# Five places of a long single-core kernel where the order of work is changed

**Trace summary.** The page is one execution under the profiler, slowest core; times in us unless marked ns, Lnnn a source line. Parts: engine busy times, 40 slices in busy tenths (PEclk is TensorE's granted clock), DMA queues, the critical chain, the costliest instruction groups (busy, mean ns, idle before and its releaser), DMA issues.

```text
span 986.9 us, 12385 instructions
## 1 busy us (share of the span) xinstructions
PE 968.8 (98%) x4798; PEld 776.7 (79%) x4798; DVE 576.6 (58%) x851; ACT 494.9 (50%) x686; POOL 5.7 (1%) x13
## 2 busy tenths in 40 slices
PE   8999999999999999999999999999999999999996
PEld 6877888888878877788888888877778788888885
DVE  5554766555355455666655437588774675546434
ACT  6654644434344664644444337556675454445332
POOL 0000000000000000000000001000000000000000
PEclk9999999999999999999999999999999999999998
DMA  8715555555445420554555549433324455545551
GB/s 348 226 56 180 185 196 185 176 196 182 172 169 192 152 83 9 209 210 170 177 206 192 183 164 350 162 139 117 121 94 156 142 195 188 170 170 195 204 177 43
DMA packets 25924, 168.76 MB, mean 171 GB/s; under 512 B 2792, under 2 KB 3798, under 8 KB 6679
## 3 DMA queue, kind: packets, MB, share of 16 engines
q1 hardware_dynamic: 24647, 163.57, 46.6%
q0 software_dynamic: 1232, 4.57, 1.2%
HBM read 167.05 MB, written 1.08 MB: 170 GB/s over the span
## 4 chain that ended last, share of the span: by engine, by line
PE 92%; DVE 3%; ACT 2%; DMA 1%; issue 1%; SPq 0%; ACTq 0%; DVEq 0%
PE ps L1438 78%; PE ps L1554 1%; PE ps L2097 1%; PE ps L1771 1%; PE ps L2108 1%; DVE w_both L872 1%; DMA x_sb<-in_x 1%; PE ps L2127 1%; PE ps L2196 1%; PE ps L1834 1%; ACT w_both L412 1%; PE ps L1663 1%; PE ps L1654 1%; PE ps L1514 1%; PE ps L1626 1%
## 5 line engine op out<-in xcount | busy, mean ns | idle before, releaser
L872 DVE TENSOR_TENSOR w_both<-raw,w_both 128x2048 fp32r<-128x2048 f32 x150 | 342.1, 2286 | 205.9 <-ACT w_both L412 205.9
L1438 PE MATMUL ps<-w_both,a_hi 128*128 128x512 f32 (+1 forms) x1536 | 414.8, 392 | 3.6 <-DVE m_lo L910 1.9
L412 ACT ACTIVATE w_both<-raw 128x2048 fp32r<-128x2048 f32 x150 | 286.4, 1916 | 184.3 <-DMA raw<-in_down 43.6
L1438 PEld LDWEIGHTS ps<-w_both,a_hi 128*128 128x128 f32 x1536 | 281.1, 188 | 64.6 <-issue 10.5
L1438 PE MATMUL ps<-w_both,a_lo 128*128 128x512 f32 (+1 forms) x768 | 235.2, 387 | 0.0
L1438 PEld LDWEIGHTS ps<-w_both,a_lo 128*128 128x128 f32 x768 | 143.6, 188 | 30.3
L1438 PE MATMUL ps<-w_both,h_hi 128*128 128x512 f32 x576 | 158.4, 396 | 0.0
L1438 PEld LDWEIGHTS ps<-w_both,h_hi 128*128 128x128 f32 x576 | 107.5, 188 | 25.7
L1438 PE MATMUL ps<-w_both,h_lo 128*128 128x512 f32 x288 | 90.5, 395 | 0.0
L1438 PE MATMUL ps<-w_both,m_hi 128*128 128x512 f32 x256 | 71.4, 401 | 0.0
L587 ACT ACTIVATE mlp_a<-ps,tiny 128x256 f32<-128x256 f32 x44 | 18.5, 471 | 98.5 <-PE ps L1438 98.5
(11 more groups left out here) (241 smaller groups left out, 686.6 us busy)
## 6 DMA issues: line engine op xcount, KB each, us to landing
raw<-in_a_gu SPq DMA_DIRECT2D x22, 1024.0 KB, 4.8
raw<-in_b_gu SPq DMA_DIRECT2D x22, 1024.0 KB, 4.8
raw<-in_up SPq DMA_DIRECT2D x16, 1024.0 KB, 4.8
raw<-in_down SPq DMA_DIRECT2D x16, 1024.0 KB, 4.8
raw<-in_a_down SPq DMA_DIRECT2D x11, 1024.0 KB, 4.8
raw<-in_b_down SPq DMA_DIRECT2D x11, 1024.0 KB, 4.8
raw<-in_front SPq DMA_DIRECT2D x8, 1024.0 KB, 4.9
raw<-in_gates SPq DMA_DIRECT2D x8, 1024.0 KB, 4.8
```

What stands on the lines that cost most here:

```text
L412: A_(ring(w_hi, us)[:, 0:n], ring(raw, us)[:, 0:n], ACT.Copy).then_inc(s_hi, 1)
L872: V.tensor_tensor(ring(w_lo, us)[:, 0:n], ring(raw, us)[:, 0:n], ring(w_hi, us)[:, 0:n].bitcast(fp32), ALU.subtract).then_inc(s_lo, 1)
L1438: ins = MM(ps[:, b + T, 0:wd], chT(parts[ap_], c, T), wp[wp_][:, off:off + wd], start=(c == first and pn == 0), stop=(c == last and pn == 2))
```

**Starting point.**

| what | value |
|---|---|
| median of 3 runs | 988.96 us (988.57 to 989.46) |
| the profiled execution | 988.66 us, span of its trace 986.9 us |
| TensorE (PE) busy | 968.8 us, 98% of the span |
| weight load into TensorE (PEld) | 776.7 us, 79% |
| VectorE (DVE), ScalarE (ACT) busy | 576.6 us (58%), 494.9 us (50%) |
| granted TensorE clock, mean | 0.997 |
| one weight split on ACT (L412), on DVE (L872) | 1916 ns, 2286 ns |
| one transposed chunk on ACT (L437), on DVE (L910) | 476 ns, 477 ns |
| one load of a unit by DMA, issue to landing | 4.8 us |

**Task.**

```python
# between the first and the second layer: two norms of the same x, with different gammas
kv = rmsnorm(x, kv_norm) @ w_kv                     # shared keys and values, width 1536
proj = rmsnorm(x, norm_mix) @ w_q                   # queries, width 1024
...
# the end of the second layer's mixer
x = x + jnp.concatenate([sb_out, mem_out], axis=-1) @ w_out
...
# the third layer: one wide projection of the normed x (its first 2048 columns are "front")
# and, at its end, two branches gated and summed, then an output product
x = x + (ga * (o_a @ w_branch_a) + gb * (o_b @ w_branch_b)) @ w_out_2
```

**Change tried.**

1. Between the first and the second layer, the transposed x is written with one gamma (the keys' norm) inside `enter_norm`; the rows with the queries' gamma are written later, by ScalarE after the first block of keys has been emptied, by VectorE after the split of the fourth key unit. The queries' product and the transposes that reuse the PSUM banks wait on a new semaphore for them, `s_qnl`; the queries' `wide_job` gets a `need` that waits before each of its pieces.
2. In the second mixer, `out_piece(4)` goes ahead of the first `mem_values`.
3. There too, the left half's last unit, `out_columns(3, 0)`, goes ahead of `out_columns(2, 1)`, and the first right-hand unit is cut in two around the second `mem_values`.
4. In the third layer's projection, `split_hi` of unit 4 goes ahead of a table load and of the first block's emptying.
5. `wide_job("branch_a", ...)` is written out: both units' left half first, then both units' right half.

```diff
@@ -176,6 +176,7 @@
         s_tabp, s_tab, s_tabd, s_strip = sem("table_product"), sem("table_copied"), sem("table_stored"), sem("strips_loaded")
         s_gamT, s_gam = sem("gamma_transposed"), sem("gamma_copied")
         s_ssq, s_rst, s_half, s_sig = sem("squares_summed"), sem("rms_inverted"), sem("half_multiplied"), sem("gates_ready")
+        s_qnh, s_qnl = sem("query_rows_hi"), sem("query_rows_lo")
         s_tp, s_nhi, s_nlo = sem("normed_transposed"), sem("normed_hi"), sem("normed_lo")
         s_dve, s_act = sem("dve_chain"), sem("act_chain")
         s_gfin, s_tin, s_sbc = sem("final_gamma_loaded"), sem("table_inputs_loaded"), sem("sb_consts_loaded")
@@ -610,7 +611,17 @@
             split_hi(U0["a_down"] + 10)
 
 
-            enter_norm("b_mix", "a_down", "b_mix", [(GCOL["kv_norm"], a_hi), (GCOL["b_norm_mix"], m_hi)], "kv")
+            enter_norm("b_mix", "a_down", "b_mix", [(GCOL["kv_norm"], a_hi)], "kv")
+
+            def query_rows_hi():
+
+                for c in range(KC):
+                    if c % 2 == 0:
+                        act.wait_ge(s_nlo, 4 * SET["b_mix"] + c // 2 + 1)
+                    g = GCOL["b_norm_mix"] + c
+                    ins = A_(ch(m_hi, c), bank(4 + c // 2, S * (c % 2), S * (c % 2) + S), ACT.Copy, scale=gam[:, g:g + 1])
+                    if c % 2:
+                        ins.then_inc(s_qnh, 1)
             for b in range(3):
                 if b:
                     split_hi(U0["kv"] + 2 * b + 2)
@@ -618,6 +629,8 @@
                     split_hi(U0["kv"] + 2 * b + 3)
                 act.wait_ge(s_mm, U0["kv"] + 2 * b + 2)
                 empty_group(G0["kv"] + b, both(kvB, 2 * SB, 512 * b), "b_mix")
+                if b == 0:
+                    query_rows_hi()
             split_hi(U0["q"] + 1)
             rest("q", 4)
             for r in range(4):
@@ -688,6 +701,7 @@
             act.wait_ge(s_fin, 1)
             squares("mix2", x_sb, 0)
             squares("mix2", x_sb, 1)
+            split_hi(U0["front"] + 4)
             act.preload_act_table(ACT.Exp)
 
             def front_block(job, b, done, col, n=512):
@@ -713,7 +727,6 @@
                 A_(x2(n, 0), x2_tokens(n), ACT.Copy).then_inc(s_x2h, 1)
             f0 = U0["front"]
             front_block("front", 0, f0 + 2, 512 * FRONT_BLOCKS[0])
-            split_hi(f0 + 4)
             split_hi(f0 + 5)
             front_block("front", 1, f0 + 4, 512 * FRONT_BLOCKS[1])
             split_hi(U0["cmp_k"])
@@ -1083,9 +1096,17 @@
             rest("a_down", 11)
 
 
-            enter_norm("b_mix", "a_down", 11, "b_mix", [(GCOL["kv_norm"], a_hi, a_lo), (GCOL["b_norm_mix"], m_hi, m_lo)],
-                       "kv")
-            for j in range(3, 6):
+            enter_norm("b_mix", "a_down", 11, "b_mix", [(GCOL["kv_norm"], a_hi, a_lo)], "kv")
+            split_lo(U0["kv"] + 3)
+            for c in range(KC):
+                if c % 2 == 0:
+                    dve.wait_ge(s_qnh, c // 2 + 1)
+                g = GCOL["b_norm_mix"] + c
+                ins = V.scalar_tensor_tensor(ch(m_lo, c), bank(4 + c // 2, S * (c % 2), S * (c % 2) + S), gam[:, g:g + 1],
+                                             ch(m_hi, c).bitcast(fp32), ALU.mult, ALU.subtract)
+                if c % 2:
+                    ins.then_inc(s_qnl, 1)
+            for j in range(4, 6):
                 split_lo(U0["kv"] + j)
             presplit("q")
             rest("q", 4)
@@ -1796,6 +1817,8 @@
             def b_round(r, after):
                 def call():
                     pe.wait_ge(s_gact, after)
+                    if r < 4:
+                        pe.wait_ge(s_qnl, r + 1)
                     t, c0 = B_ROUNDS[r]
                     two_chunks(4 + (r if r < 4 else r % 2), lambda c, T: srcs[t](c0 + c, T))
                 return call
@@ -1805,7 +1828,7 @@
                 pe.wait_ge(s_qkc, 6)
                 b_round(4, q_left)()
                 b_round(5, q_left)()
-            wide_job("q", 4, MH, before={0: {1: b_round(0, keys_in), 3: b_round(1, keys_in)},
+            wide_job("q", 4, MH, need=lambda c: pe.wait_ge(s_qnl, c // 2 + 1), before={0: {1: b_round(0, keys_in), 3: b_round(1, keys_in)},
                                          1: {0: b_round(2, keys_in), 2: b_round(3, keys_in)}}, tail=first_queries)
 
             def sb_scores(p):
@@ -1893,18 +1916,20 @@
             out_piece(2)
             mem_transposes("mem_b", 0)
             out_piece(3)
+            out_piece(4)
             mem_values("mem_b", 1, 0)
-            out_piece(4)
             mem_transposes("mem_b", 1)
             out_piece(5)
-            mem_values("mem_b", 1, 1)
             group_free(G0["b_out"] + 1)
             pe.wait_ge(s_olo, O0["mem_b"])
-            for j in range(3):
-                out_columns(j, 1).then_inc(s_mm, 1)
+            out_columns(0, 1, (0,))
+            mem_values("mem_b", 1, 1)
+            out_columns(0, 1, (1,)).then_inc(s_mm, 1)
+            out_columns(1, 1).then_inc(s_mm, 1)
             pe.wait_ge(s_lo, U0["b_out"] + 4)
             pe.wait_ge(s_olo, O0["nsa"])
             out_columns(3, 0).then_inc(s_half, 1)
+            out_columns(2, 1).then_inc(s_mm, 1)
             out_columns(3, 1, (0,))
             x_flips("b_out", 0)()
             out_columns(3, 1, (1,)).then_inc(s_mm, 1)
@@ -2169,7 +2194,20 @@
                     pe.wait_ge(s_mx, nb + 1)
                     flips(lambda T: tok(gates, 2 * D, T), (2 * nb, 2 * nb + 1))
                 return call
-            wide_job("branch_a", 2, MH, tail=mix_flips(0))
+            def a_columns(j, nb, ks=(0, 1)):
+
+                return mult_pieces(U0["branch_a"] + j, [(2 * j + k, 2 * PAIR[G0["branch_a"] + nb], 512, D * k + 512 * nb)
+                                                        for k in ks], MH, 0, 3)
+            group_free(G0["branch_a"])
+            pe.wait_ge(s_lo, U0["branch_a"] + 1)
+            a_columns(0, 0)
+            pe.wait_ge(s_lo, U0["branch_a"] + 2)
+            a_columns(1, 0).then_inc(s_half, 1)
+            group_free(G0["branch_a"] + 1)
+            a_columns(0, 1).then_inc(s_mm, 1)
+            a_columns(1, 1, (0,))
+            mix_flips(0)()
+            a_columns(1, 1, (1,)).then_inc(s_mm, 1)
             wide_job("out2", 4, AH, before={0: {2: mix_flips(1)}}, need=normed("branches"), tail=x_flips("out2", 0))
             up_need = normed("mlp2")
```

**Predicted.** The prediction took TensorE to bound the kernel, so closing its idle time counts: 988.96 - 4.8 for five waits + 0.6 for the queries' new waits = 984.8 us. It predicted 984.7 us, range 983.3 to 986.3.

**Effect.** The kernel needs nearly the same time, 0.23% less.

With the change the kernel takes 987.15 us (median of 12 runs, 985.41 to 987.96) against 989.00 us before (988.57 to 989.46, 12 runs): a ratio of 0.9977, 95% interval 0.9970 to 0.9984. It is faster, by 1.9 us, where 4.3 us had been forecast. The span of the profiled execution goes from 986.9 to 985.5 us, and TensorE's busy time rises from 968.8 to 971.0 us although it does the same 4798 matmuls.

What follows compares the result with a forecast made beforehand.

Steps and rivals of the forecast that it cites:

- five waits worth 4.8 us: TensorE's waits on the queries' low rows (two), copied probabilities, a projection unit and the mixed branches: all go, together 4.8 us.
- one wait of 0.8 us staying: Second mixer's end: the transposes' wait for x stays 0.8 us, since moving the left half's end earlier shortens nothing.
- the 1.3 us wait for the mixed branches goes: At the first branch's product: one more 2.7 us product between the half's end and its transposes removes 1.3 us.
- both waits on low rows: Keys' start, where each transposed chunk was written twice: with one gamma the low rows come in time, saving 1.9 us.
- The rows moved to later: Queries' rows written later cost ScalarE and VectorE about 3.8 us, while the split they delay is wanted some microseconds later.
- the way to a slower kernel that the prediction named: Moved rows hold up key splits or PSUM banks: keys' 1.9 us lost, TensorE stands 3.8 us more, 990.5 us; slower 0.02.
- the wait for the copied probabilities: Second mixer: the output piece now running ahead fills this 0.7 us wait.
- the 0.9 us: Wide projection: the wait for a unit goes, its split moving ahead of a table load and an emptying; 0.9 us.
- The queries' 16 waits: Queries' product: a wait before each of 16 pieces costs 0.04 us a piece, 0.6 us in all.

**Why the prediction was right and where it was wrong.**

The forecast was 984.7 us (its sum gives 984.8), 4.3 us faster, from five waits worth 4.8 us and a new cost of 0.6 us, with one wait of 0.8 us staying. The kernel became faster, but by 1.9 us, and the time of 987.15 us lies above the range, which ended at 986.3.

**The main cause.** The first branch's product was reordered so that its second weight unit is multiplied 2.7 us earlier, and VectorE makes that unit's low part only behind two gate multiplications of 2.35 us. TensorE therefore stood idle for 1.93 us where before it stood for 1.3 us a little later, and in nine of twelve runs, by their mean clock, the engine then ran at half its clock for a while, 3.4 us in the trace. With other matmuls, whose product nobody uses, put into the idle time, the clock stayed at full in the trace and the next 30 matmuls took 7.10 us where they had taken 8.74, so the clock's share is 1.64 us. With the split moved ahead of the multiplications on VectorE, and nothing else touched, the kernel took 983.84 us where the kernel before took 989.64 beside it, without a trace of the wait or of the half clock. With the old order of this product and the four other parts of the change it took 985.68 us. From the start of the second branch's product to the start of the last product, the traces give 146.68 us before, 149.01 with the change, 147.38 with the idle time filled and 145.13 with the split moved.

**The step that failed: "the 1.3 us wait for the mixed branches goes".** The prediction took the 1.3 us wait to go because one more 2.7 us product would lie between the end of the branch's left half and its transposes. That wait did go. But the step looked at the consumer behind the moved product, the transposes that gain 2.7 us of cover, and put at nothing what the moved product itself needs: the second unit's low part. The timeline before shows where VectorE made it:

```profile
752.87 2.29 DVE L872 TENSOR_TENSOR w_both<-raw,w_both 128x2048 fp32r<-128x2048 f32 x1 [6.35 <-ACT w_both L412]
...
756.14 2.35 DVE L1343 TENSOR_TENSOR gates<-gates,ps 128x1024 f32<-128x1024 f32 x2 [0.98 <-PE ps L1438]
...
758.41 4.49 DVE L872 TENSOR_TENSOR w_both<-raw,w_both 128x2048 fp32r<-128x2048 f32 x2
```

The split that was done at about 755 us was the first unit's; the second unit's came in a group of two behind the multiplications, from 758.4 to 762.9 us, where nobody had to wait for it. VectorE takes its instructions in the order of its program: in the changed trace ScalarE had both high parts ready by 751.0 us, and VectorE, idle from 751.5 to 752.4 us while it waited for the multiplications' input, did not take up the split that could have been done. (The Trainium skill says the same on its page "PSUM — Partial Sum Buffer", section "Engine vs sequencer instructions": the queues of ScalarE, VectorE and GpSimd are strictly first in, first out. The trace agrees for VectorE, with 0.98 us of idle time ahead of the multiplications.) At 2.3 us lost for 1.3 us expected, this seam is 3.6 us off the forecast: 1.93 us of new wait and 1.64 us of half clock, less the 1.29 us of old wait that went, make 2.28 of the 2.33 us that the traces before and after differ by in this stretch.

**The keys' norm: right.** With one gamma instead of two written at the keys' start, both waits on low rows go. 1.9 us had been forecast, the traces show 2.04; some of the excess lies in the first piece behind the second wait, which took 1.46 us and takes 1.36 without it. The rows moved to later, reckoned at 3.8 us (the trace has 3.0 us of them on ScalarE and 3.2 on VectorE), cost nothing; no wait on them shows on TensorE, so the way to a slower kernel that the prediction named did not come about.

**The second mixer: right, on both counts.** Putting an output piece ahead of the memory heads' values closes the wait for the copied probabilities: 0.7 us forecast, 0.76 found. Moving the left half's end earlier was expected to gain nothing, because VectorE adds to x only behind the split of the next job's first unit, which hangs on that unit's load, which hangs on the first output unit. The wait is 0.8 us as before, and the chain of waits after shows the same links in a row: load 4.89, splits 1.93 and 2.29, addition 1.14 us. No run has this move alone.

**The wide projection: right.** The fourth unit's split ahead of a table load takes the 0.9 us away, and 0.2 us more: the two pieces behind the old wait took 2.97 us, where two take 2.73 in a steady run. In the trace the first weight load behind the wait starts 0.03 us ahead of its matmul, and 0.22 us ahead in a steady run, which may be the reason; no run tests it. Together 1.1 us. The split itself waited 0.42 us for its data, so it went about as far forward as it could.

**The queries' 16 waits: wrong.** They were to cost 0.6 us, read off two rows: nine pieces of 1.363 us in the queries without waits, 54 of 1.400 us in the last product with them. After the change the same nine pieces, now each with a wait, take 12.27 us, the same to the hundredth. A wait that is already met cost nothing here. The longer pieces of the last product must then belong to its matmuls: in steady stretches those that read the hidden tiles take 394 to 396 ns in the mean, where those of the queries take 390 to 392, and the excess is spread over all six of a piece. Why those tiles are slower is open. By luck the 0.6 us hid part of the other error: without it the forecast would have been 984.1 us.

**What to carry to other kernels.**

When work is moved earlier on the bounding engine, check both ends: what it frees behind it, and for each operand what its producer does ahead of it in its own program; an operand that was in time for the old place may stand behind something long, and the cure is then to move the producer's step as well. A row that names a buffer and not the unit in it does not say which unit it was: count the units. A short idle time on TensorE can cost nearly twice its length through the clock (here 1.93 us and 1.64 us more), and a wait that hangs on two things gives nothing back when only one of them is moved.

**What was not expected of the hardware.**

An idle time of 1.93 us was followed, in nine of twelve runs of the changed kernel and in four of ten of the kernel in which only the first branch's product was reordered, by a lower mean clock (0.995 or 0.996 against 0.997 or 0.998), and in both traced cases by some 3.4 us at half clock that began about 1.2 us (0.7 us in the other) after the matmuls had resumed, reckoned from the share of half clock in the first window. The idle time of 1.3 us at nearly the same place, before the change, was followed by none in its trace, and 20 runs of that kernel all have 0.997 or 0.998. So one kernel gave two groups of times, some 1.6 us apart, though nothing in its order had changed. With other matmuls in the idle time, and 0.21 us of it left, the clock stayed at 1.00 in the trace. The Trainium skill's page "TensorE: Matmul & The Clock Gate", Part 1, section "What's actually happening", describes the two levels: a gate passes every pulse or half of them, by how busy the engine has been. The records agree, with 1.00 and 0.50 as the levels in this stretch; a window of the trace that reads 0.61 or 0.69 holds some of both.
